# Twenty convolution taps and a quarter of the gate-building low parts move to GpSimd in a fused two-block fp32 kernel

**Trace summary.** How to read it: one execution, slowest core, us unless ns; L and a number is a source line. 1 busy time by engine, 2 the same in 40 slices (tenths; PEclk the granted TensorE clock), 3 DMA queues, 4 the chain that set the end, 5 groups by cost and what they waited for, 6 DMA issues and landing times.

```text
span 2941.2 us, 50075 instructions
## 1 busy us (share of the span) xinstructions
PE 2906.0 (99%) x20826; PEld 2729.2 (93%) x20826; DVE 2238.8 (76%) x3655; ACT 1648.3 (56%) x2521; POOL 260.5 (9%) x233
## 2 busy tenths in 40 slices
PE   9999999999999999999999999999999999999999
PEld 9999999999999999999988888889999998888888
DVE  6887887887788747899766667776769986666676
ACT  5575654566545456556555555556545565555554
POOL 0010001010101001640000000000147000000000
PEclk9999999999999999999999999999999999999999
DMA  7773577775267544557976667655455688666673
GB/s 251 274 261 112 180 271 276 277 271 194 90 251 286 201 172 167 180 180 263 318 249 229 220 224 252 224 193 199 171 187 187 218 305 267 230 233 231 235 244 129
DMA packets 153681, 654.40 MB, mean 222 GB/s; under 512 B 10508, under 2 KB 77648, under 8 KB 78960
## 3 DMA queue, kind: packets, MB, share of 16 engines
q1 hardware_dynamic: 97744, 584.99, 56.8%
q10 hardware_dynamic: 55296, 64.76, 6.5%
q0 software_dynamic: 416, 1.45, 0.2%
HBM read 616.55 MB, written 34.61 MB: 221 GB/s over the span
## 4 chain that ended last, share of the span: by engine, by line
PE 81%; DVE 13%; DMA 3%; ACT 2%; issue 1%; DVEq 0%; ACTq 0%; SPq 0%
PE ps L642 13%; PE ps L632 9%; PE ps L634 9%; PE ps L633 9%; PE ps L637 8%; PE ps L639 8%; PE ps L638 8%; PE ps L643 7%; DVE w_lo L1662 4%; DMA gates<-at 3%; PE ps L842 2%; PE ps L716 1%; PE ps L719 1%; PE ps L717 1%; DVE at L2222 1%; DVE raw L1657 1%
## 5 line engine op out<-in xcount | busy, mean ns | idle before, releaser
L1662 DVE TENSOR_TENSOR w_lo<-raw,w_hi 128x1024 fp32r<-128x1024 f32 x933 | 1140.1, 1231 | 461.6 <-ACT w_hi L1191 460.1
L1191 ACT ACTIVATE w_hi<-raw 128x1024 fp32r<-128x1024 f32 x1000 | 1048.2, 1055 | 540.3 <-PE ps L643 151.4
L632 PE MATMUL ps<-h_hi_lo,w_hi 128*128 128x256 f32 x3248 | 903.3, 278 | 6.6 <-DVE w_lo L1662 5.3
L633 PE MATMUL ps<-h_hi_lo,w_hi 128*128 128x256 f32 x3248 | 894.0, 275 | 0.0
L634 PE MATMUL ps<-h_hi_lo,w_lo 128*128 128x256 f32 x3248 | 893.9, 275 | 0.0
L632 PEld LDWEIGHTS ps<-h_hi_lo,w_hi 128*128 128x128 f32 x3248 | 624.0, 192 | 11.0 <-issue 6.9
L633 PEld LDWEIGHTS ps<-h_hi_lo,w_hi 128*128 128x128 f32 x3248 | 624.3, 192 | 0.3 <-issue 0.2
L634 PEld LDWEIGHTS ps<-h_hi_lo,w_lo 128*128 128x128 f32 x3248 | 624.4, 192 | 0.0
L637 PE MATMUL ps<-w_hi,at 128*128 128x512 f32 x1024 | 388.4, 379 | 1.9 <-DVE at L2240 1.9
L638 PE MATMUL ps<-w_lo,at 128*128 128x512 f32 x1024 | 388.1, 379 | 0.0
L639 PE MATMUL ps<-w_hi,at 128*128 128x512 f32 x1024 | 388.1, 379 | 0.0
(11 more groups left out here) (299 smaller groups left out, 3799.6 us busy)
## 6 DMA issues: line engine op xcount, KB each, us to landing
raw<-in_peer_u SPq DMA_DIRECT2D x128, 1024.0 KB, 5.0
raw<-in_peer_v SPq DMA_DIRECT2D x128, 1024.0 KB, 5.0
raw<-in_ffn_gu SPq DMA_DIRECT2D x87, 1024.0 KB, 4.8
raw<-in_ada_w SPq DMA_DIRECT2D x48, 1024.0 KB, 4.9
raw<-in_ffn_down SPq DMA_DIRECT2D x44, 1024.0 KB, 4.8
gates<-at ACTq DMA_DIRECT2D x32, 1024.0 KB, 6.5
at<-gates ACTq DMA_DIRECT2D x24, 1024.0 KB, 6.2
raw<-in_w_in SPq DMA_DIRECT2D x16, 1024.0 KB, 4.7
```

The lines of the kernel that those rows point to most:

```text
L632: e.matmul(o, lhs[0], rhs[0], start=start, stop=False)
L633: e.matmul(o, lhs[0], rhs[1], start=False, stop=False)
L1191: e.activation(whi[:, u % NPAIR, :], raw(k, half), ACT.Copy).then_inc(hi_done.hit(u), 1)
L1662: e.tensor_tensor(wlo[:, m % NPAIR, :], raw(k, half), whi[:, m % NPAIR, :].bitcast(FP), ALU.subtract).then_inc(w_lo_dve.hit(m), 1)
```

**Timings so far.**

- median of 3 runs: 2946.6 us (2944.89 to 2947.31)
- the profiled execution's own time, its span: 2943.01 us, 2941.2 us
- TensorE busy: 2906.0 us (99%)
- VectorE, ScalarE, GpSimd busy: 2238.8 (76%), 1648.3 (56%), 260.5 us (9%)
- granted TensorE clock, mean: 0.996
- chain that ended last: TensorE 81%, VectorE 13%, DMA 3%
- TensorE's idle time before L632, put down to w_lo of L1662: 5.3 us in the whole kernel

**Task.**

```python
D_MODEL, SEQ, DEPTH = 1024, 256, 2
CONV_CH, CONV_K, D_FF = 512, 31, 2816

def conv_module(a, g, conv_w, conv_b, conv_norm):
    u = a * jax.nn.sigmoid(g)
    # causal depthwise convolution: 31 taps for each of 512 channels
    y = lax.conv_general_dilated(u, conv_w[:, None, :], (1,), [(CONV_K - 1, 0)],
                                 dimension_numbers=("NWC", "WIO", "NWC"), feature_group_count=CONV_CH)
    return jax.nn.silu(rms_norm(y + conv_b, conv_norm))

def first_block(x, ...):
    for l in range(DEPTH):
        x = x + 0.5 * swiglu(rms_norm(x, ffn1_norm[l]), ffn1_w_gate[l], ffn1_w_up[l], ffn1_w_down[l])
        h = rms_norm(x, mix_norm[l])
        a, g, q, k, v = jnp.split(h @ w_in[l], splits, axis=-1)
        conv_out = conv_module(a, g, conv_w[l], conv_b[l], conv_norm[l])
        ...  # q, k: rms_norm per head; differential attention of 4 heads, causal, with a relative bias
        x = x + jnp.concatenate([conv_out, diff_out], axis=-1) @ w_out[l]
        x = x + 0.5 * swiglu(rms_norm(x, ffn2_norm[l]), ffn2_w_gate[l], ffn2_w_up[l], ffn2_w_down[l])
    return x

def sgu_mixer(h, w_in, b_in, ln_g, ln_b, w_s, b_s, w_out):
    u, v = jnp.split(jax.nn.gelu(h @ w_in + b_in), 2, axis=-1)
    ...  # v: layer norm, then a masked product over the positions of a block of 128
    return (u * s) @ w_out

def peer_ffn(h, w_query, sub_keys, expert_u, expert_v):
    ...  # 8 heads; top 16 of 128 x 128 experts for each token, gates = softmax(best)
    a = jax.nn.gelu(jnp.einsum('tkd,td->tk', expert_u[idx], xb)) * g
    return jnp.einsum('tk,tkd->td', a, expert_v[idx])

def second_block(x, c, ...):
    c_act = jax.nn.silu(c)
    for layer in range(DEPTH):
        sh1, sc1, g1, sh2, sc2, g2 = jnp.split(c_act @ ada_w[layer] + ada_b[layer], 6, axis=-1)
        h = modulate(rmsnorm(x, norm_mix[layer]), sh1, sc1)
        y = retention_mixer(h, ...) if layer % 2 == 0 else sgu_mixer(h, ...)
        x = x + g1[:, None, :] * y
        x = x + g2[:, None, :] * peer_ffn(modulate(rmsnorm(x, norm_ffn[layer]), sh2, sc2), ...)
    return rmsnorm(x, norm_final)
```

**Modification.**

- TensorE makes 42 taps of channel groups 2 and 3 instead of 62 (all of group 3, and taps 20 to 30 of group 2) and adds the rest with one identity product. GpSimd makes taps 0 to 19 of group 2, two at a time: a multiply of 128x2x256 (adjacent shifts of u by two tap columns), and an add into mca; at the end it adds the two halves. Four taps stand before its wide copy (wide_or_conv_p), sixteen behind it.
- The counts of taps between the steps of the attention on TensorE become smaller; ScalarE builds 42 diagonals instead of 62, six in each step of the down projection.
- In the gate building the low parts of every second up-weight pair (18, 20, ... 28: six pairs, twelve units a layer) are made by GpSimd instead of VectorE.
- In the output projection of the gating unit, VectorE makes the low parts that the joint first two outputs need before it waits for the first output.

```diff
@@ -32,6 +32,7 @@
 NBUILD = 12
 DUE = [2 * NTOP + (g + 1) * 2 * NBUILD // 16 for g in range(16)]
 NPAIRS = NRING // 2
+NCONV = 20
 NSUM = {1: 7, 2: 4, 3: 7, 4: 7, 5: 4, 6: 7, 7: 7, 9: 7}
 
 
@@ -147,7 +148,8 @@
             if i >= 1:
                 add(("peer_u", l), u, 1, "v" if i == 1 else "p", i - 1)
         add(("peer_u", l), u, NPOOL - 7, "p", 7)
-        add(("peer_u", l), u, NPAIRS - NPOOL, "v", NPOOL)
+        for i in range(NPOOL, NPAIRS):
+            add(("peer_u", l), u, 1, "p" if NTOP < i < NTOP + NBUILD and (i - NTOP) % 2 else "v", i)
         for i in range(64):
             add(("peer_v", l), v, 1, "v", i)
             if i + NPAIRS < 64:
@@ -333,7 +335,7 @@
         qk_sqrt = signal("qk_sqrt", lambda l: l + 1)
         qk_inv = signal("qk_inv", lambda l: l + 1)
         qk_wide_a = signal("qk_wide_act", lambda l: l + 1)
-        qk_wide_p = signal("qk_wide_pool", lambda l: l + 1)
+        wide_or_conv_p = signal("wide_or_conv_p", lambda l, conv=False: 2 * l + 1 + conv)
         qk_row = signal("qk_row", lambda l, i: 4 * l + i + 1)
         qk_normed = signal("qk_normed", lambda l, i: 4 * l + i + 1)
         sc_done = signal("sc_done", lambda l, hh, m: 8 * l + 2 * hh + m + 1)
@@ -526,7 +528,9 @@
         mo = carve(4, 2)
         assert end[0] <= 14336
         carve, end = carver(place, 14336)
-        mdiag = carve(62, 128)
+        mdiag = carve(62 - NCONV, 128)
+        mca, mcp = carve(2, T), carve(2, T)
+        carve(NCONV * 128 - 1024)
         carve, end = carver(place, -(-end[0] // T) * T)
         cat_hi, cat_lo = carve(8, T, dt=FR), carve(8, T, dt=FR)
         mrx = place(end[0], 4, 2, 2, 128)
@@ -618,6 +622,8 @@
         ATTEND, FINISH = {1: 0, 2: 1, 4: 2, 5: 3}, {2: 0, 3: 1, 5: 2, 6: 3}
         acc = psum[4:8]
 
+        CONV = [(3, k) for k in range(31)] + [(2, k) for k in range(NCONV, 31)]
+
         def tap(l, k, i):
             return col("conv_w", l)[:, k * 4 + i:k * 4 + i + 1]
 
@@ -830,18 +836,20 @@
 
             def mixer(l):
                 q = (1, 4)[l]
-                taps = list(range(62))
+                taps = list(range(len(CONV) + 1))
 
                 def conv(count):
                     for n in taps[:count]:
-                        i, k = n // 31, n % 31
+                        if n == len(CONV):
+                            w.wait_ge(wide_or_conv_p, wide_or_conv_p(l, True))
+                            e.matmul(conv.bank[:, 0:T], ident, mca[:, 0, :], start=False, stop=True).then_inc(conv_done.hit(l), 1)
+                            continue
+                        i, k = CONV[n]
                         if n == 0:
                             conv.bank = take(conv_banks, ("conv", l))
                             w.wait_ge(diag_ready, diag_ready(l))
-                        w.wait_ge(u_ready, u_ready(l, 2 + i))
-                        t = e.matmul(conv.bank[:, i * T:(i + 1) * T], mdiag[:, n, :], mu_[:, 2 + i, k:k + T], start=k == 0, stop=k == 30)
-                        if n == 61:
-                            t.then_inc(conv_done.hit(l), 1)
+                        w.wait_ge(u_ready, u_ready(l, i))
+                        e.matmul(conv.bank[:, (i - 2) * T:(i - 1) * T], mdiag[:, n, :], mu_[:, i, k:k + T], start=n in (0, 31), stop=n == 30)
                     del taps[:count]
 
                 def qk_sums(i):
@@ -856,7 +864,7 @@
 
                 def qk_rows(i):
                     b = take(turn_banks, ("qkr", l, i))
-                    wide = qk_wide_a if i < 2 else qk_wide_p
+                    wide = qk_wide_a if i < 2 else wide_or_conv_p
                     w.wait_ge(wide, wide(l))
                     for z in range(2):
                         for tt in range(2):
@@ -914,23 +922,23 @@
                 project_rows(q, ("w_v", l), 0, l, ("v", l), lambda: qk_sums(3))
                 turn_banks = Banks([banks.ids[(banks.at + d) % 6] for d in (-1, 0)])
                 wide_banks = Banks([banks.ids[(banks.at + d) % 6] for d in (1, 2, 3, 4)])
-                conv(8)
+                conv(6)
                 qk_rows(0)
                 qk_rows(1)
-                conv(4)
+                conv(3)
                 scores(0)
                 qk_rows(2)
                 qk_rows(3)
                 for i in range(1, 4):
-                    conv(5)
+                    conv(3)
                     scores(i)
-                conv(3)
+                conv(2)
                 for i in range(4):
                     turn(i)
-                    conv(3)
+                    conv(2)
                     attend(i)
                     conv(2)
-                conv(4)
+                conv(3)
                 columns(0)
                 columns(1)
                 conv(62)
@@ -1257,10 +1265,10 @@
                     if l > 0:
                         w.wait_ge(conv_done, conv_done(l - 1))
                     w.wait_ge(loads["ident"], 16)
-                    for n in range(n0, min(n0 + 8, 62)):
-                        t = e.activation(mdiag[:, n, :], ident, ACT.Copy, scale=tap(l, n % 31, 2 + n // 31))
-                    if n == 61:
-                        t.then_inc(diag_ready.hit(l), 1)
+                    for n in range(n0, min(n0 + 6, len(CONV))):
+                        t = e.activation(mdiag[:, n, :], ident, ACT.Copy, scale=tap(l, CONV[n][1], CONV[n][0]))
+                        if n == len(CONV) - 1:
+                            t.then_inc(diag_ready.hit(l), 1)
 
                 def a_split(f):
                     w.wait_ge(gu_mul, gu_mul(c, f))
@@ -1281,7 +1289,7 @@
                     w.wait_ge(gu_scaled, gu_scaled(c, f))
                     e.activation(sg[f % 2][:, 0], sg[f % 2][:, 0], ACT.Silu).then_inc(silu_done.hit(c, f), 1)
                 a_split(21)
-                out_project(q + 1, (f"{which}_down", l), 22, gains, (lambda m: diagonals(l, 8 * m)) if c in (0, 2) else None)
+                out_project(q + 1, (f"{which}_down", l), 22, gains, (lambda m: diagonals(l, 6 * m)) if c in (0, 2) else None)
 
             def mixer(l, gains):
                 q = (1, 4)[l]
@@ -1701,7 +1709,8 @@
 
             def out_project(q, key, K, scale, gains=None, c=None):
                 for m in range(KT):
-                    w_lo_upto(unit[key, 0] + ((m + 1) * K - 1) // BLK + NPAIR)
+                    together = max(m, 1) if key == "sgu_out" else m
+                    w_lo_upto(unit[key, 0] + ((together + 1) * K - 1) // BLK + NPAIR)
                     s = scale if isinstance(scale, float) else scale[:, m:m + 1]
                     w.wait_ge(*out_after(c, key, K, m))
                     xm = as_halves(x[:, m:m + 1, :])
@@ -2324,11 +2333,27 @@
                             t.then_inc(pool_step.hit(), 1)
                 t.then_inc(sq_added.hit(q), 1)
 
+            def conv(l, first, last):
+                w.wait_ge(u_ready, u_ready(l, 2))
+                for k in range(first, last, 2):
+                    u = mu_[:, 2, k:k + T]
+                    two = bass.AP(tensor=u.tensor, offset=u.offset, ap=[u.ap[0], [1, 2], [1, T]])
+                    taps = col("conv_w", l)[:, k * 4 + 2:k * 4 + 7:4].unsqueeze(2).broadcast_to([128, 2, T])
+                    w.wait_ge(pool_step, pool_step.n)
+                    e.tensor_tensor(mcp if k else mca, two, taps, ALU.mult).then_inc(pool_step.hit(), 1)
+                    if k:
+                        w.wait_ge(pool_step, pool_step.n)
+                        e.tensor_tensor(mca, mca, mcp, ALU.add).then_inc(pool_step.hit(), 1)
+
             for l in range(L):
                 add_squares(3 * l + 1)
+                conv(l, 0, 4)
                 w.wait_ge(qk_inv, qk_inv(l))
                 e.tensor_copy(mrx[:, 2:4].rearrange("p i t z (m d) -> p (i t z m) d", m=2),
-                              mr[:, 2:4].rearrange("p i t z m -> p (i t z m)").unsqueeze(2).broadcast_to([128, 16, 64])).then_inc(qk_wide_p.hit(l), 1)
+                              mr[:, 2:4].rearrange("p i t z m -> p (i t z m)").unsqueeze(2).broadcast_to([128, 16, 64])).then_inc(wide_or_conv_p.hit(l), 1)
+                conv(l, 4, NCONV)
+                w.wait_ge(pool_step, pool_step.n)
+                e.tensor_tensor(mca[:, 0, :], mca[:, 0, :], mca[:, 1, :], ALU.add).then_inc(wide_or_conv_p.hit(l, True), 1)
                 add_squares(3 * l + 2)
                 if l == 1:
                     w.wait_ge(x_upd, x_upd(5, 7))
```

**Estimate beforehand.** TensorE was taken to bound the kernel nearly everywhere. Mixers -8.8 us, gate building -4 and gating unit -1 summed to -13.8 us, with 1.3 us given back for friction: 2934 us, range 2928 to 2944.

**After the run.** Run time went up by 1.0%.

The kernel became slower: 2978.68 us (median of 4 runs, 2972.46 to 2981.26) against 2946.95 us before (2944.89 to 2950.24); the ratio is 1.0102, 95% interval 1.0089 to 1.0115. The profiled execution took 2972.46 us with a span of 2970.7 us, 29.5 us more than the span before; its mean granted clock was 0.99.

The account below looks back on a forecast made before the run.

Parts of the forecast that it names:

- TensorE then sets the pace: Gate building: 13.6 us per layer leave VectorE, but only TensorE's 2.25 us idle can go; 2 us per layer, -4 us.
- the strongest way to the other side: Gate building: VectorE holds up GpSimd, 24 low parts each 0.8 us late for TensorE, +19 us, 2952 us; slower given 0.06.
- The mixers, forecast -8.8 us: Each mixer: 8.2 us less TensorE work, last columns about 4.4 us sooner, other 3.8 us become TensorE waits; two mixers -8.8 us.
- the chain through VectorE and ScalarE: Mixer: scores, softmax, combination, turn, attention, columns; following it, the last columns come about 4.4 us sooner.
- 20 us without contention, maybe 35 with it: Mixer: time of GpSimd's eight multiply-and-add pairs after its wide copy at 252.5; sum due at about 290, should be in time.
- The idle 2.25 us of TensorE in a gate building: Gate building: TensorE busy 93.75 of 96 us, only this idle time can go; taken as 2 us per layer.
- The gating unit's low parts, forecast -1 us: Gating unit: a product waits less for its low part, -1 us.

**Why the forecast of 2934 us (2928 to 2944) was wrong.**

**The main cause.** GpSimd's operations that read SBUF hold up VectorE's operations with two SBUF inputs, by about 1.1 us for one GpSimd operation of 128x512, and the change put 48 of them into the two gate buildings, where VectorE had 95.5 of 96 us to do. It took 27.2 us of low parts from VectorE (24 of 1.13 us), and yet VectorE's busy time there rose from 105.1 to 118.0 us in the first and to 119.9 us in the second: 27.7 us more, so 54.9 us of standing still, 1.14 us for each of the 48. The gate buildings, from the float16 cast of the gates to the last gate products, grew by 12.9 and 15.5 us. The gate part alone made the kernel 28.8 us slower; with 48 extra subtractions that nothing reads, and nothing taken from VectorE, it was 52.6 us slower; with 96 memsets, which read nothing, in their place it was as fast as before (ratio 0.9998, interval 0.9986 to 1.0010).

**The step that failed: "TensorE then sets the pace", with -4 us for the gate building.** It priced a low part on GpSimd at what it costs GpSimd (2.6 us of an engine with nothing to do) and at nothing at all for VectorE. So VectorE, which was to be relieved of 13.6 us in each stage, went on setting the pace, and in place of -4 us the two stages brought +28.4. The forecast had named contention of these two engines as the strongest way to the other side, but let it act through TensorE, as low parts 0.8 us late (+19 us, 2952 us in all), and not as a loss of VectorE's own time; with the extra subtractions no low part depended on GpSimd, and the loss came all the same. The trace of the kernel before had the hint, in the squares that GpSimd makes of 128x256 (0.61 us in most places) and the add behind them:

```profile
649.20 1.52 POOL L2318 TENSOR_TENSOR tmp_h<-x 128x256 f32<-128x256 f32 x1 [5.38 <-DVE x L1711]
650.80 0.79 POOL L2322 TENSOR_TENSOR tmp_h<-tmp_h 128x256 f32<-128x256 f32 x1
...
650.93 1.75 DVE L1662 TENSOR_TENSOR w_lo<-raw,w_hi 128x1024 fp32r<-128x1024 f32 x1
```

GpSimd's square took 1.52 us in place of 0.61, and VectorE's low part, begun behind GpSimd's add, 1.75 us in place of 1.22; the same pair stands at 173.92 and 174.04 us. So a collision stopped either engine. The forecast allowed for it on GpSimd's side alone.

The Trainium skill, "SBUF — State Buffer", section "Who interferes with whom", states this rule: an instruction of VectorE with two SBUF inputs contends with a GpSimd instruction that reads SBUF, and not with one that only writes it; the contention is an exclusive lock. The traces agree with the rule: 2.30 in place of 1.22 us beside subtractions, 1.22 us beside memsets, and no lengthening where one of two inputs is in PSUM (1.01 us for two scores, 1.02 without GpSimd). The lock does not seem to cover the whole of both operations: a colliding pair came every 2.05 to 2.2 us, where the two alone take 1.28 and 1.13 us, 2.41 in sum.

**The mixers, forecast -8.8 us, brought about +3 us.** TensorE's work did fall by 8.2 us in each, and the chain through VectorE and ScalarE was rightly seen as the new limit: with 16 of GpSimd's 20 taps left out, the first mixer was 4.18 us shorter (4.4 forecast) and the kernel 9.7 us faster than before. What failed is the same thing as in the gate buildings: contention was put on GpSimd's side alone ("20 us without contention, maybe 35 with it"). GpSimd was in time, its sum ready at 276.6 us where it was due at about 293.8, but VectorE's busy time in the attention grew from 38.7 to 46.1 us for the same operations, and the mixer went from 39.89 to 41.09 us. With the whole gate part undone the kernel took 2947.55 us, 2.7 us over the kernel before.

**The idle 2.25 us of TensorE in a gate building** brought nothing even without contention. With GpSimd only filling those low parts with zeros, VectorE had 8 us to spare in 96, and the kernel took 2945.82 us against 2944.44, no gain. In the second gate building TensorE waited 3.6 us for ScalarE, which the stores of the gates hold; in the first its idle time did fall to 0.8 us, and the same products took 1.2 us longer at a slightly lower granted clock (0.99). Why the clock was lower there was not looked into.

**The gating unit's low parts, forecast -1 us**, came as told by the trace (no run took this part by itself): in its stretch TensorE waited 2.6 us for low parts before, and 0.9 us after, with a new wait of 0.9 us for an update of x. The lead of the kernel before over the kernel after shrank there from 18.7 to 17.8 us.

**The sum:** +2.4 us for the mixers, +2.5 in stretches before the first gate building that the change does not touch, +12.9 and +15.5 for the gate buildings, +0.9 behind the first of them and -0.9 for the gating unit, -3.8 behind the second: 29.5 us of span. The +2.5 and the -3.8 are not explained. They lie in unchanged code, and executions of one kernel differ by more: the run with the gate part undone ranged from 2944.38 to 2953.38 us.

**What to carry to other kernels.**

Work moved to an idle GpSimd was paid by VectorE too, where GpSimd read SBUF while VectorE ran operations with two SBUF inputs: some 1.1 us of VectorE for each 128x512 operation, nearly as much as the 1.13 us of a whole 128x1024 low part that it saved, and two such operations were needed for one. Put such work where VectorE waits or reads PSUM, never beside a full VectorE, and price what the receiving engine does to its neighbour, not only its own time. And before counting an idle gap as gain, look for the second engine that keeps nearly the same pace.

**What the runs showed of the hardware.**

- A VectorE operation of 1.13 us (128x2048 float16 or 128x1024 float32, two inputs) took 2.21 us beside a GpSimd subtraction of 128x512, whose own time rose from 1.28 to 2.05 us; the sizes of VectorE's short operations hardly matter (0.35 to 1.31 us at 128x128): in the mixer each held operation ends just after GpSimd's own.
- A scalar multiply of 128x256 with one tensor input (line 1886 of the kernel after) rose from 0.35 to 1.13 us: it began at 270.88 us, behind a GpSimd multiply that began at 270.79. The same line took 0.34 us at 279.30, when GpSimd had finished. So two tensor inputs are probably not the only form that is held up; it is one instruction of eight, and no run took this apart.
- GpSimd memsets of 128x512 took 0.52 us and left VectorE's two-input operations at 1.22 us.
- The granted clock of TensorE over the first gate building fell from 1.00 (the upper level, 2.4 GHz) to a mean of 0.94 in the kernel after, in the stage with waits of up to 3.2 us, and its busy time for the same 1148 records rose from 103.5 to 109.7 us. VectorE was busy 118.0 of the 118.6 us there, so the slower clock lay mostly beside VectorE's work and did not set the length of the stage; its share was not measured by itself.
